# The second half of the output weights split by GpSimd, and the table of roots loaded behind the first half

**Profiler page.** The page is one execution under the profiler, slowest core; times in us unless marked ns, Lnnn a source line. Parts: engine busy times, 40 slices in busy tenths (PEclk is TensorE's granted clock), DMA queues, the critical chain, the costliest instruction groups (busy, mean ns, idle before and its releaser), DMA issues.

```text
span 2855.8 us, 38973 instructions
## 1 busy us (share of the span) xinstructions
PE 2796.6 (98%) x14256; PEld 2390.3 (84%) x14256; DVE 1685.2 (59%) x2890; ACT 1058.7 (37%) x1954; POOL 229.6 (8%) x375
## 2 busy tenths in 40 slices
PE   8999999999999999999999999999999999999998
PEld 7998888878888888888798988888788888888887
DVE  6642888875545555455566438888745555455455
ACT  5332888883211111111244238888722111111112
POOL 0000452100000000000100013411000000000000
PEclk9999999999999999999999999999999999999999
DMA  5656884312111111111146577744211111111111
GB/s 200 195 186 205 191 200 114 90 68 81 45 44 44 54 49 44 44 58 52 46 177 189 173 219 189 183 101 97 74 67 45 55 48 44 44 58 45 44 51 59
DMA packets 150322, 283.57 MB, mean 99 GB/s; under 512 B 15024, under 2 KB 104752, under 8 KB 140464
## 3 DMA queue, kind: packets, MB, share of 16 engines
q1 hardware_dynamic: 139568, 252.45, 29.2%
q0 software_dynamic: 10624, 29.41, 3.7%
HBM read 208.90 MB, written 72.88 MB: 99 GB/s over the span
## 4 chain that ended last, share of the span: by engine, by line
PE 90%; DVE 4%; issue 3%; ACT 1%; DMA 1%; DVEq 0%; SPq 0%; ACTq 0%
PE ps L1540 24%; PE ps L1356 22%; PE ps L1555 19%; PE ps L1436 8%; PE ps L1450 7%; PE ps L1482 6%; PE ps L1316 1%; PE ps L1475 1%; PE ps L1492 1%; PE ps L1398 1%; PE ps L1427 1%; DVE x L1270 1%; DVE vbuf L1257 1%; ACT rbuf L932 1%; DVE hn L1011 1%
## 5 line engine op out<-in xcount | busy, mean ns | idle before, releaser
L1555 PE MATMUL ps<-w_dn,hid 128*128 128x512 f32 x3072 | 711.8, 391 | 1.4
L1540 PE MATMUL ps<-hT,w_up 128*128 128x512 f32 x3072 | 702.5, 389 | 3.3 <-DVE hT L994 3.3
L1555 PEld LDWEIGHTS ps<-w_dn,hid 128*128 128x128 f32 x3072 | 574.0, 188 | 132.4 <-DVE x L1270 14.0
L1540 PEld LDWEIGHTS ps<-hT,w_up 128*128 128x128 f32 x3072 | 576.2, 188 | 123.1 <-ACT rbuf L932 3.8
L1356 PE MATMUL ps<-ws,hT 128*128 128x384 f32 (+3 forms) x2688 | 520.8, 352 | 6.1 <-DVE hT L994 5.0
L1356 PEld LDWEIGHTS ps<-ws,hT 128*128 128x128 f32 x2688 | 467.2, 192 | 38.1 <-DVE hT L994 5.5
L1270 DVE TENSOR_TENSOR x<-ps,x 128x512 f32<-128x512 f32 x512 | 343.0, 689 | 227.4 <-PE ps L1555 226.2
L1257 DVE TENSOR_TENSOR vbuf<-rbuf 128x512 f32<-128x512 f32 x128 | 88.6, 692 | 370.6 <-ACT rbuf L932 370.6
L994 DVE TENSOR_TENSOR pT<-ps,pT 128x512 fp32r<-128x512 f32 (+1 forms) x448 | 281.6, 664 | 6.8 <-ACT pT L879 5.7
L932 ACT ACTIVATE rbuf<-ps 128x512 f32<-128x512 f32 x128 | 76.6, 598 | 553.9 <-PE ps L1540 553.9
L879 ACT ACTIVATE pT<-ps 128x512 fp32r<-128x512 f32 (+1 forms) x448 | 240.7, 581 | 92.6 <-PE ps L1450 89.6
(11 more groups left out here) (94 smaller groups left out, 2265.1 us busy)
## 6 DMA issues: line engine op xcount, KB each, us to landing
raw<-in_wstream SPq DMA_DIRECT2D x76, 1024.0 KB, 4.8
head<-feats SPq DMA_DIRECT2D x192, 256.0 KB, 6.0
feats<-tst SPq DMA_DIRECT2D x128, 192.0 KB, 2.6
values<-vst POOLq DMA_DIRECT2D x32, 384.0 KB, 3.3
head<-values SPq DMA_DIRECT2D x24, 512.0 KB, 4.0
biasC<-in_bias_c SPq DMA_DIRECT2D x16, 768.0 KB, 11.5
raw<-in_wstream SPq DMA_DIRECT2D x12, 768.0 KB, 5.8
x_park<-x SPq DMA_DIRECT2D x16, 512.0 KB, 8.5
```

Of the source, the lines that this page charges most:

```text
L1540: last = pe.matmul(ps[:, k % 2, :], w_up[slot_of(l, 1 if first else 0)][:, w1, kt, ft * P:(ft + 1) * P], hT[:, w2, kt, sh * 512:(sh + 1) * ...
L1555: last = pe.matmul(ps[:, 2 + m % 4, :], hid[slot_of(l + 1, slot)][:, w1, ft, s * P:(s + 1) * P], w_dn[slot_of(l, 0 if last_group else 1)][ ...
```

**Old kernel.**

- median of 3 runs: 2857.73 us
- profiled execution: 2857.64 us, span 2855.8 us
- TensorE busy: 2796.6 us, 98%
- VectorE busy: 1685.2 us, 59%
- ScalarE busy: 1058.7 us, 37%
- GpSimd busy: 229.6 us, 8%
- granted TensorE clock, mean: 0.995

**Task.**

```python
for l in range(DEPTH):                       # 2 layers
    h = rms_norm(x, g_mix[l])
    proj = h @ w_in[l]
    ...                                      # 6 latent heads (A), 6 dilated heads (B), 4 grid heads (C)
    mixed = jnp.concatenate([
        rms_norm(o_a.reshape(b, s, WIDTH_A), out_norm_a[l]),
        rms_norm(o_b.reshape(b, s, WIDTH_B), out_norm_b[l]),
        rms_norm(o_c.reshape(b, s, WIDTH_C), out_norm_c[l]),
    ], axis=-1)
    x = x + mixed @ w_out[l]
    h2 = rms_norm(x, g_mlp[l])
    x = x + jnp.square(jax.nn.relu(h2 @ w_mlp_in[l])) @ w_mlp_out[l]
return rms_norm(x, g_final)
```

**Change tried.** Unit 1 of o0 is no longer split by ScalarE and VectorE. GpSimd does both parts (`output_split`): it waits for the unit's data and for the leading part of unit 0, casts the leading part, waits until VectorE has counted the rest of unit 0, and subtracts. It stands behind GpSimd's last block. ScalarE's table of roots is taken behind unit 0 rather than ahead of the last steps. Ahead of their o1 units ScalarE and VectorE wait for GpSimd's count, so that both semaphores still count in order, and two waits at layer 1's first weights count the 2 that `split_lo` starts with.

```diff
--- before.py
+++ after.py
@@ -651,9 +651,21 @@
                 n = unit_len("a", half)
                 off = half * unit_len("a", 0)
                 pool.wait_ge(split_hi, l * NU + NU + half + 1)
-                pool.wait_ge(split_lo, l * NU + NU + half)
+                pool.wait_ge(split_lo, l * NU + NU + half + 2)
                 s = ws[slot_of(l + 1, SLOT["a"])]
                 pool.tensor_tensor(s[:, LO, off:off + n], raw[:, half, 0:n], words(s[:, HI, off:off + n]), ALU.subtract)\
+                    .then_inc(split_lo, 1)
+
+            def output_split(l):
+
+                u, n, off = unit_of("o0", 1), unit_len("o0", 1), unit_len("o0", 0)
+                pool.wait_ge(raw_in[u % 2], (l * (NU // 2) + u // 2 + 1) * 16)
+                pool.wait_ge(split_hi, l * NU + u)
+                s = ws[slot_of(l, SLOT["o0"])]
+                pool.tensor_copy(s[:, HI, off:off + n], raw[:, u % 2, 0:n]).then_inc(split_hi, 1)
+                pool.drain()
+                pool.wait_ge(split_lo, l * NU + u + 2)
+                pool.tensor_tensor(s[:, LO, off:off + n], raw[:, u % 2, 0:n], words(s[:, HI, off:off + n]), ALU.subtract)\
                     .then_inc(split_lo, 1)
 
             for l in range(DEPTH):
@@ -690,6 +702,7 @@
                         else:
                             park_grid(l, n - 1)
 
+                output_split(l)
                 if l < DEPTH - 1:
                     for half in range(2):
                         next_split(l, half)
@@ -886,8 +899,6 @@
                         act.activation(probability(l, i), score(i), ACT.Exp, bias=a_nm[:, i:i + 1],
                                        scale=-1.0 if ITEMS[i][0] == "B" else 1.0,
                                        accum_out=a_den[:, i:i + 1]).then_inc(p_ready, 1)
-                    if i == NI:
-                        use_table(ACT.Sqrt)
                     for b in blocks_at(i):
                         if b < NB - 1:
                             copy_sum(b)
@@ -896,7 +907,7 @@
                             copy_back(b)
                 act.wait_ge(pv_done, l * NB + NB - 2)
                 split_job(l, "o0", 0)
-                split_job(l, "o0", 1)
+                use_table(ACT.Sqrt)
                 act.wait_ge(o_ready, l * NB + NB - 1)
                 act.wait_ge(grid_back, (l + 1) * HC * 16)
 
@@ -906,6 +917,8 @@
                     if t == 4:
                         act.wait_ge(o_ready, (l + 1) * NB)
                     if t in (4, 5):
+                        if t == 4:
+                            act.wait_ge(split_hi, l * NU + unit_of("o0", 1) + 1)
                         split_job(l, "o1", t - 4)
 
                 norm(l, ST, O, [(0, HA * HD), (HA * HD, (HA + HB) * HD), ((HA + HB) * HD, DM)], output_weights)
@@ -1061,7 +1074,7 @@
             dve.wait_ge(const_in, 16 * 3)
             for l in range(DEPTH):
                 if l:
-                    dve.wait_ge(split_lo, l * NU + 2)
+                    dve.wait_ge(split_lo, l * NU + 2 + 2)
                     for hf in range(2):
                         split_job(l, "bq", hf)
                 dve.wait_ge(gl_in, (l + 1) * 16)
@@ -1207,12 +1220,13 @@
                     if t >= 3:
                         residual(l, acc + t - 3, 0, t - 3)
                     if t in (5, 6):
+                        if t == 5:
+                            dve.wait_ge(split_lo, l * NU + unit_of("o0", 1) + 1 + 2)
                         split_job(l, "o1", t - 5)
 
                 groups = [(0, HA * HD), (HA * HD, (HA + HB) * HD), ((HA + HB) * HD, DM)]
                 dve.wait_ge(gain_in, (l * 3 + 2) * 16)
                 norm_scale(l, ST, 0, O, groups)
-                split_job(l, "o0", 1)
                 norm_lo(l, ST, 0)
                 norm_scale(l, ST, 1, O, groups)
                 output(NB - 1)
```

**Predicted.** TensorE, busy 98%, was taken as the bound, so the first projection matmul (622.84) sets the time. GpSimd's reads holding VectorE make it 4.4 us later per layer: 2857.64 + 2 x 4.4 = 2866.4, stated as 2866.5; range 2857 to 2872.

**Outcome.** The edit hardly moved the run time (+0.34%).

The changed kernel takes **2867.20 us** (median of 6 runs, 2865.43 to 2868.72); the kernel before, run beside it, 2857.01 (6 runs, 2855.13 to 2864.28). The ratio is 1.0034, 95% interval 1.0024 to 1.0045: slower by 10.2 us. The profiled execution took 2867.16 us, 9.5 more than that of before.

What follows compares the result with a forecast made beforehand.

Steps and rivals of the forecast that it cites:

- The product stood: VectorE's 0.43 us product with the reciprocals, wanted at 613.91, would be held by GpSimd's copy until 615.65.
- the first scaling stood: Joint: GpSimd's rest, first by about 0.1 us, would make VectorE's first scaling some 4.5 us instead of 0.62.
- VectorE keeps its turn: Rival, chance 0.14: VectorE's three scalings get in ahead of GpSimd's rest, only the copy costs; time 2857.6.
- GpSimd hinders nobody: Rival, chance 0.08: no hold on VectorE, projection 1.49 us earlier in each layer; time 2854.7.
- slow copy: Rival, chance 0.18: GpSimd's copy takes 4.63 us instead of 2.4, moving all behind it 2.23 a layer; 2870.9.
- only the later scalings stand: Rival counted within the forecast's 0.60: first scaling gets in, second and third stand; 0.7 a layer more, 2867.8.
- GpSimd's cast: GpSimd's copy of 2048 columns at the joint, 613.45 to 615.85: 2.4 us, half its two-operand slope plus 0.18 start.
- ends 616.08: Layer 0 joint: end of VectorE's product with the reciprocals after waiting for GpSimd's copy, releasing ScalarE's statistics.
- GpSimd's rest: GpSimd's subtraction at the joint, from near 618.4: 4.63 us for 2048 columns, keeping VectorE out until 622.8.
- 0.1 allowed for transposes at half clock: Joint: added to the 2.65 us from the transposes near 624.5 to the projection, giving 627.25.
- The twelve matmuls: Projection's first twelve matmuls, at half clock after the pauses: kept at 5.49 us, bounded by 2.5 either way a layer.
- The stricter count before layer 1's second weight job: nothing.: End of layer 0: it asks for GpSimd's end at 1417.37, VectorE arrives behind the whole norm; no cost.

Runs made afterwards that it cites:

- free kernel: Changed kernel with GpSimd's cast moved behind its last block and its rest held until VectorE scaled the first tile: 2853.45 us, ratio to before 0.9985.
- The fill: Changed kernel with GpSimd's subtraction replaced by a memset of the same 128x2048 that reads nothing, that unit's rest left out: 2851.82 us, one execution.
- 2852.65: Changed kernel with GpSimd only casting, early, VectorE making the rest behind the second tile's scalings, plus useless transposes (9, 6, 11): ratio to before 0.9986.
- 2853.07: Kernel with cast early and rest late, plus GpSimd's second rest for layer 1's first job held until VectorE scaled that norm's first tile: ratio to before 0.9985.
- 2853.42: Kernel before the change with useless identity transposes in TensorE's three pauses of the joint: ratio to before 0.9987.

**Why the prediction was right or wrong.**

**The time**: 2866.5 was forecast, 2867.20 measured, inside the range of 2857 to 2872. The single most likely class was "within 0.3%" (0.51), and it came out slower by 0.34% (given 0.46); the forecast lay on that line and the text said so. That the total is off by only 0.7 us is in part luck: 8.8 us were forecast for the two joints, which gave 8.1, and 1.3 came from places for which the sum had nothing.

**The mechanism held.** The product stood (1.71), the first scaling stood (its longest row is 4.83 us), GpSimd was first by 0.09 us where 0.1 was worked out (617.90 and 617.99; predicted 618.4 and 618.5), and the joint grew by 4.37 and 4.34 us where 4.4 stood in the sum. The free kernel gives the same proof from the other side: with both holds moved away the joint is 13.95. The rivals "VectorE keeps its turn" and "GpSimd hinders nobody" are out by the row of 5.76, "slow copy" by the cast of 1.90, and that only the later scalings stand by the 4.83 of the first.

**Who holds whom.** The Trainium skill (page SBUF — State Buffer, section Who interferes with whom) states that a VectorE instruction with two SBUF inputs contends with a GpSimd instruction that reads SBUF and not with one that only writes it. The fill agrees: the scalings beside it took 1.54.

**What was mis-sized.**
- *GpSimd's cast*, 2.4 from half of the two-operand slope: it took 1.90, so half a slope was too much for one operand. The step "ends 616.08" came at 615.61. The Trainium skill's figure (page GPSIMD Engine Reference, section Elementwise — side-by-side cycle accounting) had given an estimate of 1.76, nearer than mine.
- *GpSimd's rest*: 4.51, not 4.63.
- *"0.1 allowed for transposes at half clock"*: this is the term that failed. From the first transposes to the projection it took 3.38 us, not 2.75. At full clock eight transposes take 1.09, and from their start to the projection it is 2.66 to 2.67; at half clock 1.97 and 3.38. The row of half clock that I had the earlier trace rows began at 622; I did not ask whether standing longer ahead of the transposes would pull them, too, into it. (The 5.10 is not needed for that: with the rest held back they come 0.42 behind the last turn of sums and take 1.97.) The three terms make -0.5 - 0.12 + 0.63 = 0.0, so that the 4.4 fits so well is partly luck.
- *The twelve matmuls*, kept at 5.49: 5.49 in layer 0, 4.62 in layer 1, in which also the following transposes came back to 1.04. With the transposes behind them this made layer 1's loss 3.4 and not the 4.7 of layer 0. The bound of 2.5 us either way held it.
- *"The stricter count before layer 1's second weight job: nothing."* Wrong. I looked at VectorE, which reaches its count late, and passed over the same `+ 2` in `next_split`: GpSimd's second rest now waits for the completion of its first. It costs 0.2 us (7.53 to 7.72), and VectorE's scaling stands behind it.
- *Not in the sum*: the 0.8 us at the third tile of layer 0's last norm, where the output transfer that ScalarE's statistics wait for took 4.8 us to land in place of 3.6. It took 4.6 to 5.2 in four of the experiments' kernels, the table's move alone among them, and 3.6 in all the others. What makes it longer **stays open**.

**The clock** was handled as a constant that cancels. By the rows it costs 5.1 us in the kernel before and 5.8 in the changed one, so it all but cancels in the total, but not where the prediction had it: of the 4.4 that the joint grew in a layer, 0.7 is slow transposes and a slow hand-over (19.91 less 19.22), and in layer 1 faster matmuls (4.62 for 5.49) gave 0.9 back. The medians, 4.0 and 7.0, would make the difference 3.0; their intervals leave both readings open.

**What the change would have needed.** Its leading idea, ScalarE and VectorE relieved at the joint, is sound as far as the joint goes, which falls from 15.54 to 13.95 with cast early and rest late; the time, 2853.45, is 0.15% below before. It was lost by two start times, 613.44 and 617.90, each a moment before a VectorE instruction that everyone waits for. With useless transposes that version has the lowest median (2852.29); with 2852.65, 2853.07, 2853.42 and 2853.45 it makes a group 4 to 5 us below the kernel before and 14 to 15 below the changed one, within which the runs show no order.

**What to carry to other kernels.**

Before work goes to GpSimd, write down when each of its reading passes starts and which VectorE instruction with two SBUF operands starts within it; if one of these is on the path, the whole remaining pass is its price, and a wait that lets VectorE go first, or an earlier start, costs one line. Work out pauses of TensorE together with what it does behind them: the slower clock reaches the transposes as well as the matmuls, and a few useless transposes in the pause show what it costs, in the rows of the matmuls behind it sooner than in the total. A gain taken from one tile often lands on the next: look at the second tile before adding two savings.

**What the runs showed of the chip.**

- GpSimd on 128x2048 words: cast from 32-bit to the matmul format 1.90 us, fill 1.81, subtraction of two operands 4.51. A VectorE instruction held by it does its work in its last part: it ends its own normal length behind a point 0.2 us before GpSimd's row ends, and its row shows the wait as duration (4.83 instead of 0.61), not as idle time.
- Both reading passes, the cast and the subtraction, hold it; the fill beside the same scalings did not. Rests with one operand in PSUM kept their 1.29 beside the cast.
- Pauses of the same length ended once at half and once at full clock: twelve matmuls behind them took 5.36 in one kernel and 3.02 in another, and in one kernel 4.62 in layer 0 and 3.02 in layer 1. From the pauses alone I could not have told which.
- A transfer of 512 KB out of SBUF took 3.6 us to land in some executions and 4.6 to 5.2 in others, and the engine that reuses the buffer started 0.1 to 0.2 us behind its landing, also where the profile names another releaser.
- Transposes whose output nobody reads kept the granted clock up: in all four kernels that had them (before, changed, and the two with the early cast) the twelve matmuls of both joints took 3.02 to 3.07.
